# A fused two-network kernel: modulation constants of the second layer, from panels in the recurrence to row sums in the projection

### What does this kernel compute?

```python
silu_c = jax.nn.silu(c)
for l in range(DEPTH):
    mod = silu_c @ w_ada[l] + b_ada[l]
    sh_a, sc_a, g_a, sh_f, sc_f, g_f = jnp.split(mod[:, None, :], 6, axis=-1)
    hx = rmsnorm(x) * (1 + sc_a) + sh_a
    ux = hx @ w_in[l]
    uc = hc @ (w_in[l] if ctx_out else w_in[l][:, OFF_K:OFF_HQ])
    ...
    x = x + g_a * (jnp.concatenate([fx, ax, rx], axis=-1) @ w_out[l])
    x = x + g_f * swiglu(rmsnorm(x) * (1 + sc_f) + sh_f, w_gate[l], w_up[l], w_down[l])
```

### Which lines change?

All sixteen panels 32 to 47 become row sums: `ROWS_LATER` goes from 8 to 16 panels, so `later_rows()` from 16 to 32, with four rows per block instead of two beside the same eight blocks. `HG_STEPS[1]` becomes `[0]`: no panel is left in the second recurrence, and with it go its loads on SP, its products and sums on TensorE, its copies on ACT and its bias additions on DVE. The bias additions of wi1 become three spans instead of one. `dense` takes four products ahead of level 0 instead of two, and two behind each of levels 1 to 4 instead of one.

```diff
-ROWS_LATER = 8
+ROWS_LATER = 16
-HG_STEPS = [[2], [2, 0, 2, 1, 2, 1]]
+HG_STEPS = [[2], [0]]
...
-                if n == FIRST["wo1"] + 2:
-                    sp_hgrn_panels(1)
...
-                    for r in range(2 * (m - UK), min(2 * (m - UK) + 2, later_rows())):
+                    for r in range(4 * (m - UK), min(4 * (m - UK) + 4, later_rows())):
...
-                ve_ada_biases(1, ((G_A, G_A + later_rows()),), 1)
+                ve_ada_biases(1, ((G_A, SC_F), (SC_F, G_F), (G_F, MOD)), 1)
...
-            dense(3, 2 if l else 1)
+            dense(3, 4 if l else 1)
...
-                    dense(7, 1)
-                    for m in steps[u]:
-                        panel_parts(m, 7)
+                    dense(7, 2)
...
-            for m in range(2):
+            for m in range(sum(HG_STEPS[l])):
                 panel_parts(m, *parts_place(l, m))
...
-            for m in range(2, sum(HG_STEPS[l])):
-                panel_parts(m, 7)
```

### What did one profiled run look like?

The page is one execution under the profiler, slowest core; times in us unless marked ns, Lnnn a source line. Parts: engine busy times, 40 slices in busy tenths (PEclk is TensorE's granted clock), DMA queues, the critical chain, the costliest instruction groups (busy, mean ns, idle before and its releaser), DMA issues.

```text
span 3622.1 us, 56685 instructions
## 1 busy us (share of the span) xinstructions
PE 3505.3 (97%) x23020; PEld 3089.4 (85%) x23020; DVE 2446.0 (68%) x3781; ACT 1510.7 (42%) x2468; POOL 253.8 (7%) x278
## 2 busy tenths in 40 slices
PE   9998999999999899999999998999999999999998
PEld 6866889999977677899989986789998999888997
DVE  6956766565664666577677776677677767567767
ACT  3245353342432634345434544534354435234434
POOL 1031300000002130000010002010001000011000
PEclk9999899999999989999999999999999999999999
DMA  6611012212243122233223322122232233322222
GB/s 275 246 37 41 13 59 88 88 59 85 79 144 98 59 69 92 93 115 107 105 70 117 105 98 84 59 82 90 103 116 89 88 105 115 113 70 92 90 101 92
DMA packets 83139, 346.90 MB, mean 96 GB/s; under 512 B 11153, under 2 KB 13329, under 8 KB 52929
## 3 DMA queue, kind: packets, MB, share of 16 engines
q1 hardware_dynamic: 68400, 290.62, 23.0%
q0 software_dynamic: 12176, 50.55, 4.1%
q10 hardware_dynamic: 2304, 2.10, 0.2%
HBM read 337.46 MB, written 2.10 MB: 94 GB/s over the span
## 4 chain that ended last, share of the span: by engine, by line
PE 77%; DVE 9%; ACT 4%; issue 3%; DMA 1%; POOL 1%; DVEq 0%; ACTq 0%; POOLq 0%
PE PS L2536 26%; PE PS L620 19%; PE PS L587 19%; PE PS L589 3%; PE PS L1408 2%; DVE WL L564 2%; PE PS L2388 2%; ACT WH L559 2%; DVE nmax_a L1534 2%; PE PS L1422 1%; PE PS L931 1%; DMA raw<-in_panels 1%; PE PS L1442 1%; PE PS L2004 1%; PE PS L2390 1%
## 5 line engine op out<-in xcount | busy, mean ns | idle before, releaser
L564 DVE TENSOR_TENSOR WL<-raw,WH 128x2048 fp32r<-128x2048 f32 x176 | 409.1, 2328 | 181.1 <-ACT WH L559 180.9
L559 ACT ACTIVATE WH<-raw 128x2048 fp32r<-128x2048 f32 x176 | 335.0, 1908 | 286.5 <-PE PS L587 157.5
L2701 DVE TENSOR_TENSOR SL<-raw,SH 128x512 fp32r<-128x512 f32 x264 | 180.2, 687 | 55.0 <-ACT SH L2616 44.0
L2536 PE MATMUL PS<-XH_ff,SH 128*128 128x384 f32 (+1 forms) x512 | 159.6, 312 | 0.0
L620 PE MATMUL PS<-XHq,WH 128*128 128x512 f32 (+1 forms) x448 | 157.1, 351 | 2.6 <-DVE XLq L3095 2.6
L2536 PE MATMUL PS<-XL_ff,SH 128*128 128x384 f32 (+1 forms) x512 | 159.6, 312 | 0.0
L2536 PE MATMUL PS<-XH_ff,SL 128*128 128x384 f32 (+1 forms) x512 | 159.6, 312 | 0.0
L620 PE MATMUL PS<-XHq,WL 128*128 128x512 f32 (+1 forms) x448 | 154.0, 344 | 0.0
L620 PE MATMUL PS<-XLq,WH 128*128 128x512 f32 (+1 forms) x448 | 153.9, 343 | 0.0
L2591 ACT ACTIVATE SH<-raw 128x1024 fp32r<-128x1024 f32 x88 | 92.5, 1051 | 116.0 <-PE PS L587 81.1
L2363 DVE SCALAR_TENSOR_TENSOR X<-PS,mod,X 128x512 f32<-128x512 f32 x104 | 63.4, 643 | 107.7 <-PE PS L589 56.7
(11 more groups left out here) (633 smaller groups left out, 11463.8 us busy)
## 6 DMA issues: line engine op xcount, KB each, us to landing
raw<-in_panels SPq DMA_DIRECT2D x202, 1024.0 KB, 4.8
raw<-in_panels SPq DMA_DIRECT2D x248, 256.0 KB, 3.3
ada_win<-in_ada_panels POOLq DMA_DIRECT2D x24, 1024.0 KB, 5.1
piece<-in_ada_panels SPq DMA_DIRECT2D x20, 512.0 KB, 5.9
row<-in_ada_panels POOLq DMA_DIRECT2D x16, 512.0 KB, 5.7
ada_start<-in_ada_panels POOLq DMA_DIRECT2D x6, 1024.0 KB, 13.0
X<-in_xT SPq DMA_DIRECT2D x4, 768.0 KB, 8.0
FX<-in_dft_x POOLq DMA_DIRECT2D x2, 1024.0 KB, 5.8
```

The costliest lines, as they stand in the source:

```text
L559: H.up(ac.activation(WH[s].rearrange("p k n -> p (k n)"), raw[:, n % 2, :], ACT.Copy), n)
L564: L.up(ve.tensor_tensor(WL[s].rearrange("p k n -> p (k n)"), raw[:, n % 2, :], WH[s].bitcast(F32).rearrange("p k n -> p (k n)"), ALU.subtr ...
L2536: mm = te.matmul(PS[:, banks[f](i), 0:half], w[:, op(up, q), k * P:(k + 1) * P], b[x][t][:, k, :], start=first and k == 0 and r == 0, stop ...
L2701: return ve.tensor_tensor(SL_[:, op(up, q), :], src, SH_[:, op(up, q), :].bitcast(F32), ALU.subtract)
```

### How long did it take before?

| | us |
|---|---|
| three runs, median (lowest, highest) | 3615.97 (3609.8, 3627.21) |
| the profiled execution | 3623.38 |
| its span | 3622.1 |
| second projection, blocks with context | 1058 to 1126 |
| second projection, last four blocks | 1126 to 1148 |
| Fourier mix and attention of the second layer | 1148 to 1259 |
| second recurrence | 1259 to 1336 |
| TensorE busy over the span | 3505.3 (97%) |
| DVE busy over the span | 2446.0 (68%) |

### Faster or slower?

The edit cost 0.7% of the run time.

The changed kernel takes 3643.69 us (median, 3632.14 to 3652.0) beside 3618.18 for the kernel before (3609.8 to 3627.21): 25.5 us more, ratio 1.007 with a 95% interval of 1.0048 to 1.0092. The direction, the mechanism and the place were as forecast; the size was +19.3.

What follows compares the result with a forecast made beforehand. TensorE was taken to bound the kernel, with the row-load loop pacing the changed projection. 24.8 (loop and tail) + 2.5 (clock) - 8 (recurrence) = +19.3 us on the median of 3615.97 gave 3635, range 3620 to 3652.

Steps and rivals of the forecast that it cites:

- What bounds the kernel, and the recurrence: TensorE bounds both stages; the second recurrence loses panel work, gains constant products and gets 8 us shorter, DVE next.
- the bound of 9.6: Second recurrence: largest gain, all of DVE's waits of 8.2 + 1.4 us, also with the low clock ending sooner.
- the other bound's case: Second recurrence: gain of only 5 us if the low clock lasts longer and doubles two constant products and a level.
- The loop through two buffers: Second projection: sum, next load's issue and landing set the pace of row pairs; fifteen steps take 92.9 us.
- The step of a pair behind a panel's load: Second projection: pair-to-pair step with a 1 MB weight panel's load ahead, once in four pairs, 7.5 us each.
- The undisturbed step: Second projection: pair-to-pair step without a panel's load ahead, eleven of them at 5.7 us.
- The tail: End of second projection: last pair's second row 2.0 us later, its sum, copy, split, then two blocks of 10.9 us together.
- the clock's price: Second projection's last two blocks: low clock behind a gap of several us adds 2.5 us, between 1.6 and 5.4.
- the projection's 27.3: Second projection's cost: 24.8 us from the row loop and tail plus 2.5 us for the clock.
- Rival B: Projection's row loads land sooner, 3.1 us instead of 4.1; +8 us in all, 3624; chance 0.12.
- Rival C: Projection's row loop stays hidden as with two rows per block; -8 us in all, 3608; chance 0.08.
- Rival D: Projection: waits on loads keep TensorE's clock low throughout, so TensorE sets the pace; +65 net, 3681; chance 0.05.

Runs made afterwards that it cites:

- half the loads: Changed kernel with two row loads per block instead of four, each loaded row summed twice; 3612.99 us, 0.9981 of the kernel before.
- short sums: Changed kernel with all thirty-two loads, each sum over 8 of the 1024 weights; 3630.32 us, 1.0033 of the kernel before.
- short panels: Changed kernel, loading one eighth of the columns of four weight panels beside the context blocks; 3636.63 us, 1.0053 of the kernel before.
- the projection alone: Kernel before with the changed projection, four rows per block, and the old recurrence with its eight panels; 3649.21 us, 1.0085 of the kernel before.

### Why was the prediction right or wrong?

- **What bounds the kernel, and the recurrence: right, the size partly by luck.** TensorE lost work there and the stretch became 8.8 us shorter (predicted 8, bounds 5 to 9.6). DVE was next, as said: its waits of 8.2 + 1.4 us are down to 0.2 from level 1 to level 7. In this trace the low clock ended sooner, after 6.8 us instead of 10.2, as at the bound of 9.6. In three traces of the same recurrence it lasted some 17 and the gain was 4.3, the other bound's case and a little outside it. The 8 lies between the two.
- **The loop through two buffers sets the projection's pace: right.** Runs with half the loads, with short sums and with four buffers agree with it and leave no other cause. DVE's waits are 56.1 us (predicted some 60).
- **The step of a pair behind a panel's load, 7.5 us: too short.** The four took 7.91, 9.26, 8.96 and 8.64, mean 8.7: 34.8 us instead of 30.2, **+4.6**. In both places the first row load goes out 1.4 us behind the panel's (1064.31 behind 1062.90 before, 1078.46 behind 1077.06 now). But in the loop the row load of 1074.79 was still on its way then; the panel landed after 6.4 us instead of 4.9 and the row after 7.7 instead of 6.5. The run with short panels shows that the panel's bytes make the step long; that the load already on its way makes up the rest is read from this place alone.
- **The undisturbed step, 5.7 us: slightly short.** Eleven took 66.0 us instead of 62.7, **+3.3**. The eight without a split between them are 5.4 to 6.4 and 5.74 in the mean, as taken. But the three of 6.84, 6.14 and 7.05 hold a copy and a split in DVE's queue ahead of the pair, 2.7 us, and make 2.9 of the 3.3. This queueing was named and then not put into the step.
- **The tail: right in kind.** The second row of the last pair came 2.07 later (predicted 2.0), the copy and the split as said. TensorE's first product behind the split starts at 1157.58 and the copy comes at 1164.72, 7.1 us instead of 5.4: the clock's price was 1.7, predicted 2.5 (1.6 to 5.4). In the runs with the projection alone, short sums and short panels it was 3.1, 2.6 and 3.1. From the last pair's start to the last copy it took 18.5 us instead of 19.3, **-0.8**.
- **Sum:** the projection's 27.3 became 34.2 (bounds +22 to +34.5, plus the clock), the recurrence's -8 became -8.8, the whole +19.3 became +25.5. The size of the steps failed, and of these the one behind a panel most.
- **Rival B (loads land sooner):** no; the least landing is 3.8, the median 4.8. The Trainium skill (DMA: Bandwidth & Descriptors, Anatomy of one DMA) would make it an estimated 3.2 us for 512 KB; no landing of any run here was under 3.7.
- **Rival C (hidden, faster):** no for this change. With four buffers it is what happened, near the price it named: -7.6 and -9.0 for -8.
- **Rival D (clock):** one low stretch per gap, absorbed by the loop, as worked out there; the clock didn't stay low. The warning of the Trainium skill (TensorE: Matmul & The Clock Gate, Loop structure matters more than you think) that waits on loads between matmuls drop TensorE to half rate agrees with these rows, 0.50 behind gaps of 3.3 and 3.9 us in which TensorE waited for copies that stand behind the loads. It decided nothing in the projection.

**The better version.** The change with four row buffers takes 3608.82 and 3610.81 us in two sets of runs, 0.9977 of before (0.9967 to 0.9986 in the second), and beats both kernels: about 8 us less than before, some 34 less than the changed kernel.

### What carries over to other kernels?

When work is moved to an engine with idle time, compare the round trip of its buffers (use, issue, landing) with the time per step, not only its busy time: here DVE had room for the sums and two buffers had none for the loads. Twice the buffers turned +25 us into -8. Cost the step where another queue's large load falls into the loop from the loop's own spacing, and read the granted clock in more than one trace before you trust a difference of a few us: the same recurrence took 41.8 us in one and 46.4 in another.

### What was not expected of the hardware?

- A 512 KB load took 3.7 us at the least in any run, and 7.7 and 7.2 us where it was issued 1.4 and 3.1 us behind a panel's 1 MB from another queue; each such meeting lengthened the loop by 3.0 us (34.8 - 22.9 us over four steps, with and without seven eighths of the panels' bytes).
- With more loads in flight each one was slower (median 6.5 us instead of 4.8) and the whole faster (303 GB/s in the context blocks instead of 200), with the DMA engines 85% busy and no wait of TensorE.
- In one and the same recurrence the granted clock stayed at 0.50 for 6.8 us in the changed kernel's trace and for some 17 in three others, and the stretch took 41.8 and 46.4 us; in the one trace without its constant products it was 0.50 for 27.3 us.
